# Seven of 31 depthwise-conv taps moved from TensorE to VectorE in a hybrid decoder layer on eight cores

**Profile.** One profiled execution on the slowest core, in us unless ns is written; L12 is line 12 of the kernel. 1 busy time (PEld: TensorE's weight loads), 2 busy tenths in 40 slices (PEclk: granted clock), 3 DMA queues, 4 the chain that ended last, 5 costly groups with the idle time before them and its releaser, 6 DMA issues.

```text
span 2272.9 us, 33255 instructions; the slowest of 8 cores (2234.3 to 2272.9 us)
## 1 busy us (share of the span) xinstructions
PE 2177.8 (96%) x11568; PEld 965.6 (42%) x11568; DVE 868.8 (38%) x1199; ACT 902.2 (40%) x1422; POOL 634.5 (28%) x538
## 2 busy tenths in 40 slices
PE   6999999999979889899999999999999999999896
PEld 3444444444434334344444444444444444444342
DVE  2121362722346023651356134803381237322604
ACT  1111231364325523354335533563346334642552
POOL 1000040514234042522343143404350426030321
PEclk9999888999989999999999999999999999999998
DMA  9997659799867997775876557655666556445352
GB/s 154 137 150 140 155 150 163 227 171 165 226 183 171 202 223 201 204 199 136 249 222 179 164 168 218 179 167 176 193 192 169 179 171 206 140 148 185 130 185 74
DMA packets 107827, 400.68 MB, mean 176 GB/s; under 512 B 13712, under 2 KB 54928, under 8 KB 68752
## 3 DMA queue, kind: packets, MB, share of 16 engines
q1 hardware_dynamic: 82656, 291.53, 42.2%
q0 software_dynamic: 14640, 88.15, 23.7%
q10 hardware_dynamic: 10368, 18.88, 2.5%
HBM read 432.07 MB, written 58.79 MB: 216 GB/s over the span
## 4 chain that ended last, share of the span: by engine, by line
PE 82%; DMA 9%; DVE 4%; issue 1%; POOL 1%; ACT 1%; SPq 0%; ACTq 0%; DVEq 0%; POOLq 0%
PE ps L274 78%; PE ps L426 5%; DMA wbf<-wsl 3%; DMA wsl<-wblk 2%; DMA yblk<-tt 2%; DVE sgt L297 1%; DMA h<-wblk 1%; POOL sumQ L284 1%; DMA u0d<-cvb 1%; POOL tt L284 1%; DVE cvb L284 0%; DVE tt L284 0%; DVE sumS L284 0%; DMA wsl<-wbf 0%; DVE u L284 0%
## 5 line engine op out<-in xcount | busy, mean ns | idle before, releaser
L274 PE MATMUL ps<-xbf,wsl 128*128 128x512 bf16 x2624 | 615.3, 388 | 7.0 <-DMA wsl<-wbf 3.6
L274 PE MATMUL ps<-bx,wsl 128*128 128x512 bf16 x2560 | 574.3, 382 | 19.1 <-DMA wsl<-wblk 11.9
L274 PE MATMUL ps<-h,wsl 128*128 128x512 bf16 x2496 | 544.9, 380 | 7.1 <-DMA wsl<-wblk 7.1
L280 ACT ACTIVATE tA<-ps 128x512 f32<-128x512 f32 x448 | 265.0, 594 | 462.4 <-PE ps L274 437.6
L274 PEld LDWEIGHTS ps<-xbf,wsl 128*128 128x128 bf16 x2624 | 256.3, 99 | 334.8 <-issue 71.6
L274 PEld LDWEIGHTS ps<-bx,wsl 128*128 128x128 bf16 x2560 | 249.9, 98 | 330.6 <-issue 42.0
L274 PEld LDWEIGHTS ps<-h,wsl 128*128 128x128 bf16 x2496 | 244.6, 98 | 303.5 <-issue 10.4
L284 POOL TENSOR_TENSOR tt<-tt,rstd 128x512 f32<-128x512 f32 x178 | 244.8, 1376 | 97.5 <-ACT rstd L280 74.7
L284 POOL TENSOR_TENSOR tt<-res,mu 128x512 f32<-128x512 f32 x112 | 157.6, 1407 | 384.3 <-DMA yblk<-tt 225.4
L284 POOL TENSOR_TENSOR tt<-u,mu 128x512 f32<-128x512 f32 x66 | 90.9, 1377 | 567.9 <-ACT mu L280 515.2
L274 PE MATMUL ps<-xbf,h 128*128 128x512 bf16 x1024 | 232.3, 389 | 17.2 <-DMA h<-wblk 16.9
(11 more groups left out here) (68 smaller groups left out, 1159.7 us busy)
## 6 DMA issues: line engine op xcount, KB each, us to landing
wsl<-wbf SPq DMA_DIRECT2D x218, 1024.0 KB, 6.2
wsl<-wblk POOLq DMA_DIRECT2D x38, 1024.0 KB, 14.8
rep<-u0d SPq DMA_DIRECT2D x256, 135.0 KB, 4.2
wbf<-wblk POOLq DMA_DIRECT2D x16, 1024.0 KB, 23.0
wbf<-wsl SPq DMA_DIRECT2D x16, 1024.0 KB, 16.6
yblk<-tt ACTq DMA_DIRECT2D x56, 256.0 KB, 6.1
xbf<-xblk POOLq DMA_DIRECT2D x13, 1024.0 KB, 15.3
xft<-xblk POOLq DMA_DIRECT2D x32, 256.0 KB, 6.7
```

What stands on the lines that cost most here:

```text
L274: last = e.matmul(bank_ap, lhsT=l, rhs=r, start=(start and idx == 0), stop=(stop and idx == n - 1))
L280: S.op("act", lambda e: e.activation(out=out, in_=in_, func=func, bias=bias, scale=scale), reads=reads, writes=writes)
```

**Starting point.**

| | us |
|---|---|
| median (three executions: 2255.71, 2259.0, 2650.49) | 2259.0 |
| profiled execution | 2274.43 |
| its span, slowest core | 2272.9 |
| TensorE busy | 2177.8 (96%) |
| ScalarE busy | 902.2 (40%) |
| VectorE busy | 868.8 (38%) |
| GpSimd busy | 634.5 (28%) |

**Task.**

```python
def token_mixer(x, ...):
    p = jnp.einsum("bsd,dc->bsc", x, w_in)            # D = 1024, w_in has 7 * 1024 columns
    b_a, c_a, v_a, val_b, gate_b, g_a, g_b = jnp.split(p, splits, axis=-1)
    y_a = b_a * causal_depthwise_conv(c_a * v_a, conv_a_w)              # 3 taps
    y_a = jnp.einsum("bsc,cd->bsd", y_a, w_out_a)
    u = val_b * jax.nn.sigmoid(gate_b)
    u = causal_depthwise_conv(u, conv_b_w) + conv_b_bias                # 31 taps
    u = jax.nn.silu(layernorm(u, ln_b_gamma, ln_b_beta))
    y_b = jnp.einsum("bsc,cd->bsd", u, w_out_b)
    merged = jax.nn.sigmoid(g_a) * y_a + jax.nn.sigmoid(g_b) * y_b
    return jnp.einsum("bsd,de->bse", merged, w_o)

def channel_mixer(x, w_up, w_down):
    h = jnp.square(jax.nn.relu(jnp.einsum("bsd,df->bsf", x, w_up)))     # 4096 wide
    return jnp.einsum("bsf,fd->bsd", h, w_down)

x1 = layernorm(alpha * x + token_mixer(x, ...), ln1_gamma, ln1_beta)
x2 = layernorm(alpha * x1 + channel_mixer(x1, ...), ln2_gamma, ln2_beta)
```

**Modification.**

- `KS` goes from 8 to 6: the conv on TensorE does the newest 24 taps with 24 matmuls for each chunk (before: 32, the first tap of them zero).
- The oldest `KD` = 7 taps are done on VectorE, each a `scalar_tensor_tensor` that adds a weighted, shifted copy of the chunk to `u` (512 columns, bf16 in, f32 in and out). The copy `un` (128 x 518, bf16) is one more load for each chunk, issued after those of `rep`; it has three buffers.
- The square is now taken from `u` in SBUF after the taps. Square, sums and the next `spread` are a function of their own, `conv_sums`, called later than the taps.
- Order in a pass: before, three convs in S3 (after j = 1, 3, 5), two in A (after j = 2, 5), three in up (after f = 8, 16, 24). After: two in S3 (matmuls and 3 taps after j = 0 and 3, the other 4 taps after j = 1 and 4, the sums after j = 2 and 5), none in A, six in up (after f = 0, 5, 10, 15, 20, 25, with sums after f = 9, 14, 19, 24, 29, 31). The convs of pass 0 stay in stage F and in the first A stage, where each chunk's sums come just ahead of the next conv.

```diff
-KS = 8
+KS = 6
+KD = KB - 4 * KS
+NUN = 3
+NW = T + KD - 1
@@ spread
-            c0 = i * T + 1
+            c0 = i * T + 1 + 32 - 4 * KS
...
+            r = (8 * i + j) % NUN
+            c0 = i * T + HL + 1 - KB
+            S.dma("sp", unsem[r], un[r][:], u0d[j, :, c0:c0 + NW],
+                  reads=[("u0d", i % 2, j)] + ([("u0dh", j)] if i == 0 else []), writes=[("un", r)])
@@ conv
-        def conv(i, j, st_):
+        def conv(i, j, st_, whole=True):
...
             act(u[:, j, :], ps[b][:, :], AF.Identity, reads=[("ps", b), "cst"], writes=[("u", j)],
                 bias=pv[:, 0, j:j + 1])
+            rel(b)
+            conv_taps(i, j, 0, KD if whole else 3)
+            if whole:
+                conv_open.append((i, j))
+
+        conv_open = []
+
+        def conv_end(st_):
+            if conv_open:
+                conv_sums(*conv_open.pop(0), st_)
+
+        def conv_taps(i, j, lo, hi):
+            r = (8 * i + j) % NUN
+            for k in range(lo, hi):
+                stt(u[:, j, :], un[r][:, k:k + T], cwn[:, j, k:k + 1], u[:, j, :], ALU.mult, ALU.add,
+                    reads=[("un", r), ("u", j), "cwn"], writes=[("u", j)])
+
+        def conv_sums(i, j, st_):
             q = rt("sq", 2)
-            act(sq[q][:], ps[b][:, :], AF.Square, reads=[("ps", b), "cst"], writes=[("sq", q)],
-                bias=pv[:, 0, j:j + 1])
-            rel(b)
+            act(sq[q][:], u[:, j, :], AF.Square, reads=[("u", j)], writes=[("sq", q)])
@@ stage F of the last two passes in its order, and the first A stage
                     if j in (5, 7):
+                        conv_end(stC)
                         conv(0, (j - 5) // 2, stC)
...
             if j < 2:
+                conv_end(stC)
                 conv(0, 6 + j, stC)
             elif j == 2:
+                conv_end(stC)
                 stC.finish(0)
@@ s3_each
-                if not last and j in (1, 3, 5):
-                    conv(i + 1, j // 2, stC)
+                if not last and j in (0, 3):
+                    conv(i + 1, j // 3, stC, False)
+                if not last and j in (1, 4):
+                    conv_taps(i + 1, j // 3, 3, KD)
+                if not last and j in (2, 5):
+                    conv_sums(i + 1, j // 3, stC)
@@ stage A of the passes
-                    if j in (2, 5):
-                        conv(i + 1, 3 + j // 4, stC)
@@ up_each
-                if not last and f in (8, 16, 24):
-                    conv(i + 1, 4 + f // 8, stC)
+                if not last and f % 5 == 4 and f > 4 or f == 31:
+                    conv_end(stC)
+                if not last and f % 5 == 0 and f < 30:
+                    conv(i + 1, 2 + f // 5, stC)
```

More of the change, by code:

```diff
@@ L132, in build_nc @@
     ident4_d = nc.dram_tensor("ident4", [128, 32], F32, kind="ExternalInput").ap()
+    cwn_d = nc.dram_tensor("cwn", [128, 8, KD], F32, kind="ExternalInput").ap()
     cwa_d = nc.dram_tensor("cwa", [128, 8, KA], F32, kind="ExternalInput").ap()
@@ L164, in build_nc @@
         wsl = [sb(f"wsl{i}", [128, 4096], BF16) for i in range(NS)]
+        cwn = sb("cwn_s", [128, 8, KD], F32)
+        un = [sb(f"un{i}", [128, NW], BF16) for i in range(NUN)]
         cwa = sb("cwa_s", [128, 8, KA], F32)
@@ L186, in build_nc @@
         osem = [S.new_sem(f"o{i}") for i in range(NTT)]
-        csem = [S.new_sem(f"k{i}") for i in range(5)]
+        csem = [S.new_sem(f"k{i}") for i in range(6)]
+        unsem = [S.new_sem(f"un{i}") for i in range(NUN)]
         repsem = [S.new_sem(f"rp{i}") for i in range(NREP)]
@@ L699, in build_nc @@
         S.dma("sp", csem[2], pv[:], pv_d, writes=["cst"])
+        S.dma("sp", csem[5], cwn[:], cwn_d, writes=["cwn"])
+        tsc("dve", cwn[:], cwn[:], 0.5, None, ALU.mult, None, reads=["cwn"], writes=["cwn"])
         for j in range(8):
@@ L895 @@
     wblk = _weight_blocks(f(w_in), f(w_out_a), f(w_out_b), f(w_o), f(w_up), f(w_down))
-    taps = np.zeros((4 * KS, D), np.float32)
-    taps[4 * KS - KB:] = f(conv_b_w)
+    taps = f(conv_b_w)[KB - 4 * KS:]
+    cwn = np.ascontiguousarray(f(conv_b_w)[:KB - 4 * KS].T.reshape(8, 128, KD).transpose(1, 0, 2))
     cwb = np.ascontiguousarray(
@@ L913 @@
             xh = np.ascontiguousarray(x[b, t0 - HL:t0, :].reshape(HL, 8, 128).transpose(2, 1, 0))
-        in_maps.append({"xblk": xb, "xh": xh, "wblk": wblk, "cwb": cwb, "cwa": cwa, "pv": pv,
+        in_maps.append({"xblk": xb, "xh": xh, "wblk": wblk, "cwb": cwb, "cwn": cwn, "cwa": cwa, "pv": pv,
                         "ident4": np.tile(np.eye(32, dtype=np.float32), (4, 1))})
```

**Predicted.** The prediction took TensorE to bound the kernel. From 2259.0 us it subtracted 31.8 for fewer conv matmuls and added back 12 for waits, giving 2239 us, with a range of 2222 to 2260 us.

**After the run.** Run time went up by 0.66%.

| | before | after |
|---|---|---|
| median of eight executions, us | 2260.22 | 2275.65 |
| ratio after/before, 95% interval | | 1.0066 (1.0051 to 1.0082) |
| span of the profiled execution, slowest core | 2272.9 | 2272.6 |
| TensorE / VectorE busy, us | 2177.8 / 868.8 | 2117.8 / 1225.0 |

The kernel is slower by 0.66%, about 15 us; 2239 was predicted, with 2260 as the upper end.

The account below looks back on a forecast made before the run.

Parts of the forecast that it names:

- about 5 us in the first A stage: First A stage: about 5 us off the gain, as taps come for two chunks in a row and sums are wanted early.
- only change places: Convs moved from A to up: claimed only to change places, with no cost put on the move.
- 31.8 expected as gain: Conv matmuls on TensorE: 512 fewer of 2048, at 0.062 us each, were to give back 31.8 us.
- 12 had been taken off: Taken off the gain: about 5 us in first A stage, 5 in early passes' up stages, 2 in S3.
- TensorE bounds the kernel: Whole kernel: TensorE busy 2177.8 of 2272.9 us, so work leaving its queue shortens the time unless something makes it wait.
- A tap costs 0.752 us undisturbed, 1.104 beside GpSimd, 337 to 495 us in all: 448 taps on VectorE: 337 to 495 us added to 868.8, staying near 60% of the span and off the path.
- In up VectorE has room, and ScalarE hardly waits: Up stage: VectorE needs about 6.8 us per 10.5 us of TensorE; ScalarE, 70% busy, should hardly wait for taps.
- About 5 us in the early passes: Early passes' up stages, DMA share 1.01: about 5 us lost to longer waits for weights and added loads of un.
- Half busy: First A stage: VectorE was said to be already half busy there before the taps were added.
- About 2 us in S3 from taps beside GpSimd: S3: about 2 us off the gain, where taps meet GpSimd's LayerNorm.
- The strongest way to slower: S3 and first A: VectorE falls behind, TensorE stands 8 to 10 us each pass, about 2305 us; slower by over 2%: 0.05.

**Why the prediction was wrong.**

The change does shorten TensorE's work as forecast, but the kernel becomes 0.66% slower, because two stretches near the start cannot carry what was moved into them. Two steps of the prediction failed.

- The seven VectorE taps of a chunk were priced at about 5 us in the first A stage. VectorE is busy 17 to 18 of 20 us from 240 to 280 us, TensorE stands 13.4 us for the LayerNorm's sums, and the stage grows by 14.7 us. With the taps of pass 0 left out the kernel was 0.72% (16 us) faster than the change.
- The convs that move to the up stage were taken to cost nothing ("only change places"). In passes 0 and 1, while weights are still being converted, their loads land up to 37.7 us after issue and TensorE stands 11 to 13 us at a time. These passes grow by 16.1 and 3.2 us, where 4 us each should have been saved. With four of the eight convs in S3 and four in up in these two passes the kernel was 0.75% (17 us) faster than the change.

With both, the kernel was 1.45% faster than the change and 0.79% faster than before. Set against a kernel that saves 0.5 us a conv, the first A stage lost 15.7 us, pass 0 20.1 and pass 1 7.2: together 43 us against the 31.8 expected as gain, where 12 had been taken off.

Point by point:

- *TensorE bounds the kernel, and 512 fewer conv matmuls give back 31.8 us, 4.0 us a pass.* Right. Passes 3 to 6 take 919.0 us instead of 935.0, and stage F, with six convs, 258.6 instead of 261.6. In a steady pass S3 goes from 61.6 to 58.8 us, A from 52.1 to 48.8 and up from 55.5 to 57.4.
- *A tap costs 0.752 us undisturbed, 1.104 beside GpSimd, 337 to 495 us in all.* The sum is right: 370.3 us, 0.827 each; VectorE is busy 54% of the span. But 1.104 was the mean of two sorts: in the kernel before, the 68 of these operations that overlap no GpSimd instruction took 0.750 to 0.753 us and the 60 that do took 1.50 on average. Of the 448 taps only 64 overlap one (1.28 us), the others took 0.751.
- *In up VectorE has room, and ScalarE hardly waits.* Right: in a steady up stage TensorE waits 0.5 us.
- *The convs that move from A to up "only change places".* Wrong. It counted a conv as TensorE time, not as loads of 4 x 133 KB, and 129.5 KB more for the taps, that must land while three convs pass. With six convs in up the lead is 15 tiles, about 30 us. In pass 0 the loads share the DMA engines with the weights packet for packet (533 packets and 0.50 MB against 528 and 3.83 MB in 25 us), a `rep` load took up to 37.7 us to land, TensorE stood 11 to 13 us at once and up took 76.1 us instead of 59.2. With four convs in S3 and four in up in the first two passes up took 55.4 us.
- *About 5 us in the early passes, since TensorE would wait longer for weights and the loads of un are added.* The resource was right, the size was not, and in the change itself the wait was for `rep`. Passes 0 and 1 cost 19.3 us more than before instead of 3 less (8 saved, 5 taken off), 22 us off the forecast. With the loads of un left out they took 13.6 us less in one execution; with four convs in S3 and four in up, 9.5 us less, as the wait partly moved to the weights.
- *About 5 us in the first A stage.* Right place, mis-sized: +14.7 us. "Half busy" was one window, 10.74 of 20 us, at a granted clock of 0.81, where TensorE too was slow. At full clock the whole stage held 41.5 us of VectorE work in 57.4 us (kernel before, core 6). Taps of three chunks ran in it, not of two, since those of chunk 5 were late: 3 x 5.9 us more, which makes 59.2 us of work, more than the stage took (58.6 were measured after, core 2, in a stage of 72.0). The sums come behind it. With the taps of pass 0 left out the stage took 60.0 us and the kernel 0.72% less. Asking for the sums two chunks later gave back only 4.2 us of the stage.
- *About 2 us in S3 from taps beside GpSimd.* Not seen: S3 takes 58.8 us in all steady passes, 2.8 us less than before, and its fewer conv matmuls (48 for 96, 0.062 us each) make 3.0.
- *The strongest way to slower: VectorE behind in every pass.* It is behind in the first A stage (with its run-up in stage F), not in every pass; the time, 2275.65 us, lies between the forecast and the 2305 given for this rival.

The two long stalls also cost clock. In the first A stage TensorE stood from 282.0 to 295.4 us, and its granted clock was 0.5 (1.2 GHz) from 285.6 to 299.3, so nearly 4 us of matmuls after the stall ran at half speed: eight dense ones took 3.36 us instead of 1.89. In up of pass 0 it stood from 504.9 to 515.9 us and had 0.5 from 507.5 to 521.1; the 24 matmuls of the conv took 2.75 us instead of 1.48. The Trainium skill, "TensorE: Matmul & The Clock Gate", Part 1, says that an idle array is gated to 1.2 GHz and released by work, and the trace agrees.

Left open: how the loss in passes 0 and 1 divides between the added bytes and the landing times. The run without the loads for the taps was one execution, and no run combined it with the other places or made the packets larger. Nor did a run keep all 31 taps of pass 0 on TensorE, which is what the result suggests. The load of the taps' weights, for which VectorE waited 22.1 us at the start (TensorE 2.8 us), was not tried apart either.

**What to carry to other kernels.**

Price a moved operation by all that moves with it: its loads, how many buffers ahead they are issued, and how long that lead is at the new spacing. Compare this lead with the landing time in the busiest occurrence of the stage, not with the steady median: in the kernel before that was 28.6 us in up of pass 0 against 4.2 overall. Look at the size of packets too: beside a queue with packets of 7.3 KB, one with packets of 0.94 KB moved an eighth of the bytes. And when work goes to a less busy engine, add it to that engine's windows stage by stage; at 54% of the span VectorE was still the limit of one stage. Asking for the sums two chunks later gave back 4.2 us of that stage; taking the taps away gave back 12.1.

**What was not expected of the hardware.**

- Two DMA queues that both had work moved the same number of packets, 528 and 533 in 25 us, and so 3.83 and 0.50 MB. Loads of about 135 KB, which land in a median of 4.2 us over the kernel before, took 28.6 us in up of pass 0, where the DMA share was 1.0.
- A DMA issue on SyncE, in the median 0.45 us for `rep`, took up to 6.54 us in up of pass 0 (four issues 14.45 us) and 9.98 us in up of pass 1, both at a DMA share near 1.0. What holds it up no run isolates.
- A VectorE operation of 0.751 us took 1.50 us on average where it overlapped a GpSimd instruction, so a mean over both sorts is the price of neither.
